# A decoder layer on eight cores: routing gates in a tensor of their own, normed rows stored at once as 4096 B rows, and the experts' next row tile transposed two steps ahead

**Profiler page.** One profiled execution on the slowest core, in us unless ns is written; L12 is line 12 of the kernel. 1 busy time (PEld: TensorE's weight loads), 2 busy tenths in 40 slices (PEclk: granted clock), 3 DMA queues, 4 the chain that ended last, 5 costly groups with the idle time before them and its releaser, 6 DMA issues. The chain is left out here.

```text
span 1655.9 us, 26240 instructions; the slowest of 8 cores (1604.0 to 1655.9 us)
## 1 busy us (share of the span) xinstructions
PE 1164.7 (70%) x9952; PEld 760.1 (46%) x9952; DVE 960.2 (58%) x1908; ACT 802.7 (48%) x1501; POOL 722.2 (44%) x825
## 2 busy tenths in 40 slices
PE   1878898898847777777777776676350486767684
PEld 0444444444436666676667665354250132323232
DVE  0788888888835666666676664474250243434344
ACT  0444444444447777777777775221110253536354
POOL 2445545445445545556565561356140232324241
PEclk9999999999869999999999999788655698989797
DMA  9954435552355654543446210777959115251510
GB/s 153 159 110 95 87 76 105 98 95 60 66 86 81 93 77 81 91 76 74 77 79 92 58 30 2 251 154 63 109 67 47 45 51 199 60 206 62 192 50 29
DMA packets 120350, 152.60 MB, mean 92 GB/s; under 512 B 59677, under 2 KB 93598, under 8 KB 118688
## 3 DMA queue, kind: packets, MB, share of 16 engines
q0 software_dynamic: 39616, 80.04, 25.1%
q1 hardware_dynamic: 80608, 70.89, 23.8%
HBM read 265.98 MB, written 59.42 MB: 197 GB/s over the span
## 5 line engine op out<-in xcount | busy, mean ns | idle before, releaser
L86 PE MATMUL ps<-yT,W 128*128 128x512 bf16 (+2 forms) x1280 | 250.3, 350 | 41.0 <-DMA W<-w_mix 41.0
L103 DVE SCALAR_TENSOR_TENSOR AC<-RAW,cw,AC 128x512 f32<-128x512 f32 (+1 forms) x288 | 252.6, 877 | 10.2
L86 PE MATMUL ps<-qT,kT 128*128 128x256 bf16 x576 | 149.6, 285 | 104.8 <-ACT PT L92 103.2
L86 PE MATMUL ps<-we,xT 128*128 128x512 bf16 x608 | 164.4, 420 | 83.3 <-DMA we<-s_we,wu 48.2
L92 ACT ACTIVATE PT<-ps 128x512 bf16<-128x512 f32 x288 | 171.1, 594 | 54.5 <-PE ps L86 52.2
L86 PEld LDWEIGHTS ps<-yT,W 128*128 128x128 bf16 x1280 | 121.1, 100 | 129.8 <-DMA W<-w_mix 36.7
L1880 POOL DMA_INDIRECT we<-s_we,wu x76 | 78.1, 1027 | 209.9 <-PE ps L86 185.9
L106 DVE CAST B<-ps 128x512 bf16<-128x512 f32 x128 | 88.1, 688 | 122.7 <-PE ps L86 122.5
L86 PEld LDWEIGHTS ps<-we,xT 128*128 128x128 bf16 x608 | 59.0, 105 | 175.8 <-DMA we<-s_we,wu 47.6
L103 DVE SCALAR_TENSOR_TENSOR he<-sg,X,ps 128x256 bf16<-128x256 f32 x76 | 35.8, 471 | 178.4 <-ACT sg L92 178.4
L86 PE MATMUL ps<-biasT,ident_bf 128*128 128x256 bf16 x512 | 132.0, 283 | 0.0
(11 more groups left out here) (275 smaller groups left out, 2769.2 us busy)
## 6 DMA issues: line engine op xcount, KB each, us to landing
s_we<-w_e POOLq DMA_DIRECT2D x48, 512.0 KB, 6.6
s_h<-HR SPq DMA_DIRECT2D x16, 576.0 KB, 29.3
yT<-xT POOLq DMA_DIRECT2D x8, 1024.0 KB, 14.6
Pbc<-s_P SPq DMA_DIRECT2D x32, 256.0 KB, 5.6
xt<-x_own SPq DMA_DIRECT2D x16, 512.0 KB, 6.7
we<-s_we SPq DMA_DIRECT2D x12, 512.0 KB, 6.9
W<-w_mix POOLq DMA_DIRECT2D x4, 1280.0 KB, 51.2
s_k<-OUT SPq DMA_DIRECT2D x32, 128.0 KB, 2.4
```

Of the source, the lines that this page charges most:

```text
L86: return self.put(self.e.matmul(out, lhsT=lhsT, rhs=rhs, start=start, stop=stop, **k))
L103: return self.put(self.e.scalar_tensor_tensor(out=out, in0=in0, scalar=scalar, in1=in1, op0=op0, op1=op1))
```

**Old kernel.**

- time, median of 3 runs: 1666.26 us (1647.63 to 1695.13)
- the profiled execution's own time: 1657.46 us
- its span, slowest core (core 1): 1655.9 us
- spans of the 8 cores: 1604.0 to 1655.9 us
- PE, DVE, ACT, POOL busy: 70%, 58%, 48%, 44%
- core 1, 1100 to 1240 us: PE busy, DMA share, GB/s, granted clock: 80.43 us, 0.84, 98, 0.67
- core 1, 1240 to 1298 us: the same: 0.29 us, 0.74, 36, 0.50
- core 1, 1298 to 1656 us: the same: 249.93 us, 0.32, 103, 0.88

**Task.**

```python
mix = jnp.einsum('btc,cd->btd', jnp.concatenate([y_dn, y_mb], axis=-1), w_out[l])
h = layer_norm(DEEPNORM_ALPHA * x + mix, ln1_g[l], ln1_b[l])
ffn = hierarchical_moe(h, ...)          # x of shape (4, 4096, 1024) float32
x = layer_norm(DEEPNORM_ALPHA * h + ffn, ln2_g[l], ln2_b[l])

# hierarchical_moe: softmax over 4 groups, top 1; softmax over its 4 experts, top 2
weights = pg * (pe / jnp.sum(pe, axis=-1, keepdims=True))
gates = ...                             # (tokens, 16), two nonzero in each row
for e in range(16):
    he = jax.nn.silu(xt @ w_gate[e]) * (xt @ w_up[e])       # 1024 -> 256
    y = y + gates[:, e:e + 1] * (he @ w_down[e])            # 256 -> 1024
```

**Change tried.** The row buffers lose their 128 extra columns, so that a row of s_h is 4096 B. The gates go to a buffer GR and from there, once for every four tiles, to a tensor s_g of 16 floats a token. A row tile is stored as soon as GpSimd has finished it, three steps after its projection and not ten, with 5 row buffers where there were 12. SyncE issues the gates' store and the row's store ahead of the load of the x tile of the same step. The experts' stage gathers from s_h and s_g into two buffers, which is one indirect DMA more for each row tile. It casts a row tile five steps ahead of its first use (before: three), and transposes it and evicts it ahead of the third expert of the tile before (before: ahead of its own first expert).

```diff
--- before.py
+++ after.py
@@ -156,7 +156,8 @@
     C.s_z = nc.dram_tensor('s_z', [NT_OWN, 128, 512], BF16).ap()
     C.s_we = nc.dram_tensor('s_we', [NEXP * 128, 6144], BF16).ap()
     C.s_wo = nc.dram_tensor('s_wo', [128, 8, D], BF16).ap()
-    C.s_h = nc.dram_tensor('s_h', [TOWN, ROW], F32).ap()
+    C.s_h = nc.dram_tensor('s_h', [TOWN, D], F32).ap()
+    C.s_g = nc.dram_tensor('s_g', [TOWN, GCOLS], F32).ap()
     C.s_id = nc.dram_tensor('s_id', [4 * TOWN, 1], F32).ap()
     C.s_P = nc.dram_tensor('s_P', [NTL, 512], F32).ap()
     C.s_G = nc.dram_tensor('s_G', [NTL, 512], F32).ap()
@@ -1344,11 +1345,11 @@
 
 
 NTILE = 19
-ROW = 1152
+GCOLS = 16
 NX = 6
 WPIECE = 2048
 FAR = 1048576.0
-NHR = 12
+NHR = 5
 M_I, M_P, M_GOFF, M_K, M_TID, M_E4, M_G16 = 0, 19, 20, 36, 100, 116, 120
 M_COLS = 124
 
@@ -1386,7 +1387,8 @@
     tri = sb('rtri', [128, 128], BF16)
     ones = sb('rones', [128, 128], BF16)
     xt = [sb('xt%d' % i, [128, D], F32) for i in range(3)]
-    HR = [sb('HR%d' % i, [128, ROW], F32) for i in range(NHR)]
+    HR = [sb('HR%d' % i, [128, D], F32) for i in range(NHR)]
+    GR = sb('GR', [128, NT_OWN, GCOLS], F32)
     hT = [sb('h32T%d' % i, [128, 8, 128], F32) for i in range(2)]
     st = [sb('st%d' % i, [128, 2, 6], F32) for i in range(2)]
     mv = [sb('mv%d' % i, [128, 2], F32) for i in range(2)]
@@ -1418,7 +1420,7 @@
     ld_x = [sig('o_x%d' % i, 16) for i in range(3)]
     st_h = [sig('o_sth%d' % i, 16) for i in range(NHR)]
     sc_i = [sig('o_sci%d' % i, 16) for i in range(2)]
-    ld_id, st_pad = sig('o_ids', 16), sig('o_pad', 16)
+    ld_id, st_pad, st_g = sig('o_ids', 16), sig('o_pad', 16), sig('o_stg', 16)
     N = NT_OWN
 
     with nc.Block() as block:
@@ -1550,9 +1552,7 @@
                 then(dve.stt(s4['den'][:], SEC, 1.0, s4['s1'][:], ALU.add, ALU.mult), 'den', b)
                 then(dve.put(e.reciprocal(out=s4['den'][:], in_=s4['den'][:])), 'rc', b)
                 then(dve.tt(GT[:], E2[:], KP[:], ALU.mult), 'GT', b)
-                for j in range(4):
-                    H = HR[(4 * b + j) % NHR]
-                    vec.inc(dve.ts(H[:, D:D + 4], GT[:, j, :], s4['den'][:, j:j + 1], ALU.mult), 'row', b, j)
+                vec.inc(dve.tt(GR[:, 4 * b:4 * b + 4, 0:4], GT[:], w4(s4['den'][:]), ALU.mult), 'gates', b)
                 dve.wait_ge(products, 'rank', b)
                 then(dve.tt(RK[:], bank(7)[:, 0:16].rearrange("p (a b) -> p a b", a=4), K[:, M_GOFF:M_GOFF + 16].rearrange("p (a b) -> p a b", a=4), ALU.add), 'RK', b)
                 then(dve.tt(RK[:], RK[:], OH[:], ALU.mult), 'rk2', b)
@@ -1563,9 +1563,8 @@
 
             vec.inc(dve.memset(ones[:], 1.0), 'ones')
             vec.inc(dve.memset(idt[:], FAR), 'idt0')
-            for i in range(NHR):
-                ins = dve.memset(HR[i][:, D + 4:ROW], 0.0)
-            vec.inc(ins, 'hr0')
+            vec.inc(dve.memset(GR[:], 0.0), 'gr0')
+            dve.wait_ge(vec, 'gr0')
             dve.wait_ge(ld['moe'], 0)
             for step in range(N + 5):
                 t = step
@@ -1686,12 +1685,15 @@
             ld['rb'].inc(sp.dma(rb[:], C.d_rb), 0)
             sp.wait_ge(pol, 'pad')
             st_pad.inc(sp.dma(C.s_id.rearrange("(p i) o -> p (i o)", p=128), pad[:]), 0)
-            for t in range(1, N + 10):
-                q = t - 10
-                if q >= 0:
+            for t in range(1, N + 5):
+                q = t - 3
+                if 0 <= q < N:
                     sp.wait_ge(pol, 'h', q)
-                    sp.wait_ge(vec, 'row', q // 4, q % 4)
                     st_h[q % NHR].inc(sp.dma(C.s_h[q * 128:(q + 1) * 128, :], HR[q % NHR][:]), q)
+                if q % 4 == 1 and q > 4:
+                    b = q // 4 - 1
+                    sp.wait_ge(vec, 'gates', b)
+                    st_g.inc(sp.dma(C.s_g[b * 512:(b + 1) * 512, :].rearrange("(t p) g -> p t g", p=128), GR[:, 4 * b:4 * b + 4, :]), b)
                 if t >= N:
                     continue
                 if t >= 3:
@@ -1706,6 +1708,7 @@
             sp.wait_ge(ld['g2'], 0)
             sp.wait_ge(ld['b2'], 0)
             sp.wait_ge(ld['we'], 11)
+            sp.wait_ge(st_g, 3)
             for q in range(N - NHR, N):
                 sp.wait_ge(st_h[q % NHR], q)
             sp.flush()
@@ -1718,7 +1721,8 @@
     sb = lambda name, shape, dt: es.enter_context(nc.sbuf_tensor(name, shape, dt))
     bank = lambda i: C.ps[:, i * 512:(i + 1) * 512]
     bank_bf = lambda i: C.ps_bf[:, i * 1024:(i + 1) * 1024]
-    X = [sb('X%d' % i, [128, ROW], F32) for i in range(NX)]
+    X = [sb('X%d' % i, [128, D], F32) for i in range(NX)]
+    XG = [sb('XG%d' % i, [128, GCOLS], F32) for i in range(NX)]
     Xb = [sb('Xb%d' % i, [128, D], BF16) for i in range(2)]
     xT = [sb('xT%d' % i, [128, 8, 128], BF16) for i in range(2)]
     sg = [sb('sg%d' % i, [128, DEXP], F32) for i in range(2)]
@@ -1731,9 +1735,12 @@
     products, evac, vec, pol = sig('e_products'), sig('e_act'), sig('e_vec'), sig('e_pool')
     ld_x = [sig('e_x%d' % i, 16) for i in range(NX)]
     ld_w = [sig('e_w%d' % i, 16) for i in range(4)]
+    ld_g = [sig('e_g%d' % i, 16) for i in range(NX)]
     st_o = [sig('e_o%d' % i, 16) for i in range(NX)]
     S = [(i, x) for i in range(NTILE) for x in range(4)]
     N = len(S)
+
+    TURN = {max(0, 4 * i - 2): i for i in range(NTILE)}
 
     with nc.Block() as block:
         @block.tensor
@@ -1743,13 +1750,15 @@
                 k = s + 1
                 if k < N:
                     i, x = S[k]
-                    if x == 0:
+                    if k in TURN:
+                        i = TURN[k]
                         pe.wait_ge(evac, 'Xb', i)
                         if i >= 1:
                             pe.wait_ge(evac, 'xT', i - 1)
                         for c in range(8):
                             ins = pe.tr(bank_bf(6)[:, c * 128:(c + 1) * 128], Xb[i % 2][:, c * 128:(c + 1) * 128], C.ident_bf[:])
                         products.inc(ins, 'xT', i)
+                    i, x = S[k]
                     pe.wait_ge(ld_w[x], i)
                     if k >= 2:
                         pe.wait_ge(vec, 'he', k - 2)
@@ -1780,16 +1789,16 @@
         @block.scalar
         def _(e):
             act = Eng(e)
-            for s in range(-3, N + 6):
-                if (s + 3) % 4 == 0 and 0 <= (s + 3) // 4 < NTILE:
-                    i = (s + 3) // 4
+            for s in range(-5, N + 6):
+                if (s + 5) % 4 == 0 and 0 <= (s + 5) // 4 < NTILE:
+                    i = (s + 5) // 4
                     act.wait_ge(ld_x[i % NX], i)
                     if i >= 2:
                         act.wait_ge(products, 'xT', i - 2)
                     evac.inc(act.act(Xb[i % 2][:], X[i % NX][:, 0:D], AF.Copy), 'Xb', i)
                 k = s + 1
-                if 0 <= k < N and S[k][1] == 0:
-                    i = S[k][0]
+                if k in TURN:
+                    i = TURN[k]
                     act.wait_ge(products, 'xT', i)
                     if i >= 2:
                         act.wait_ge(products, 'gu', 4 * (i - 2) + 3)
@@ -1819,20 +1828,22 @@
         def _(e):
             dve = Eng(e)
             for i in range(NX):
+                dve.memset(XG[i][:], 0.0)
                 vec.inc(dve.memset(X[i][:], 0.0), 'X0', i)
             for s in range(-1, N + 7):
                 k = s + 1
                 if 0 <= k < N:
                     i, x = S[k]
-                    dve.wait_ge(ld_x[i % NX], i)
+                    dve.wait_ge(ld_g[i % NX], i)
                     if k >= 2:
                         dve.wait_ge(products, 'tr', k - 2)
                     dve.wait_ge(evac, 'sg', k)
-                    vec.inc(dve.stt(he[k % 2][:], sg[k % 2][:], X[i % NX][:, D + x:D + x + 1], bank(4 + k % 2)[:, DEXP:2 * DEXP], ALU.mult, ALU.mult), 'he', k)
+                    vec.inc(dve.stt(he[k % 2][:], sg[k % 2][:], XG[i % NX][:, x:x + 1], bank(4 + k % 2)[:, DEXP:2 * DEXP], ALU.mult, ALU.mult), 'he', k)
                 if (s - 4) % 4 == 0 and 0 <= (s - 4) // 4 < NTILE:
                     i = (s - 4) // 4
                     p = i % 2
                     R = X[i % NX]
+                    dve.wait_ge(ld_x[i % NX], i)
                     dve.wait_ge(products, 'd', 4 * i + 3)
                     dve.wait_ge(evac, 'Xb', i)
                     for half in range(2):
@@ -1872,6 +1883,8 @@
                 pool.flush()
                 ld_x[i % NX].inc(e.indirect_dma_start(out=X[i % NX][:], out_offset=None, in_=C.s_h,
                                                      in_offset=bass.IndirectOffsetOnAxis(ap=C.ids[:, i:i + 1], axis=0), bounds_check=bound, oob_is_err=False), i)
+                ld_g[i % NX].inc(e.indirect_dma_start(out=XG[i % NX][:], out_offset=None, in_=C.s_g,
+                                                      in_offset=bass.IndirectOffsetOnAxis(ap=C.ids[:, i:i + 1], axis=0), bounds_check=bound, oob_is_err=False), i)
 
             def weights(i, x):
                 if i >= 1:
```

**Effect.** The kernel now needs 0.76% more time.

The changed kernel takes 1672.41 us (median of 20 runs, 1662.28 to 1712.56), the kernel before 1672.6 us (20 runs in the same comparison, 1647.63 to 1719.63). The ratio is 1.0076, 95% interval 1.0039 to 1.0112: slower by three quarters of a per cent, where 100 us less was forecast. Some executions take longer, often with four of the cores at a lower granted clock: times here are medians over all runs, ratios leave such runs out, and of the profile with the loads first only cores 4 to 7, which kept their clock, are read.

What follows compares the result with a forecast made beforehand. The output stage was taken as bound by its stores to s_h. An experts' gather 85 us earlier and 15 us from the experts' stage gave 1666 - 85 - 15 = 1566 us, range 1535 to 1615.

Steps and rivals of the forecast that it cites:

- the row of 4608 B, and the bunching of four stores: Output stage: stores of 4608 B rows, bunched by four, land in 29.3 us; 4096 B rows alone in under 8 us.
- the last row tile is done at 1067 + 15 x 6.2 = 1160, plus 20 us: Output stage: GpSimd keeps 6.2 us a row tile, ending tile 15 at about 1160 us plus some 20 us.
- from the end of that tile to the experts' first gather 31 us: End of output stage: of 76.5 us before, some 45 are drained backlog, so 31 remain; gather at about 1212 us.
- turning the experts' next row tile two steps ahead: Experts' stage: TensorE's 35.1 us of waits for the evicted transpose go; counted as 1 us a tile, 15 us in all.
- the second gather costs GpSimd 1.3 us a tile off the path: Experts' stage: the additional gather for each row tile takes GpSimd 1.3 us, off the path.
- The slower case as it was named: Output stage: stores slow at any row size compete with x loads; stage ends near 1325 us, total 1680; slower chance 0.02.

**Why the prediction was wrong.**

The prediction was 1566 us, faster by 100 us; the kernel measured 1672.41 us against 1672.6 us, ratio 1.0076 (1.0039 to 1.0112). Two things make up the miss, and both lie in the output stage, whose row loop normalizes, scales and stores 16 row tiles on each core.

The main cause of the measured outcome: SyncE issues its DMAs in program order, and in the changed kernel the load of each tile of x stands behind the store of the row three steps back and, once in four tiles, behind the store of the gates. VectorE waits 100 to 119 us a core for x where it waited 26 to 46 us, and the row loop of the slowest core grew from 154.1 to 204.2 us. That is more than the experts' stage gained (16 us on the slowest cores, 20 us in the median). With the loads issued first and nothing else changed the kernel took 1644.03 us, where the kernel before took 1676.06 us beside it.

And the forecast gain could not come from the row size: what made the DMA engines slow in this stage were not the rows of 4608 B but the scatters of 4 B token numbers, which both kernels have. With these scatters moved behind the last row tile the changed kernel took 1621.52 us, and with both edits 1596.36 us, beside the same 1676.06 us.

- **Step: the row of 4608 B, and the bunching of four stores, is why a store takes 29.3 us to land; a row of 4096 B on its own lands in under 8 us. This is the step that failed.** With 4608 B rows put back into the changed kernel it took 1676.24 us, where the kernel before took 1676.06 us beside it. The changed kernel itself stores 4096 B rows one tile at a time, and behind the first scatter two of its stores on core 4 took 31.6 us all the same. The price of 29.3 us was the median of one core over the whole stage; on cores 0, 3 and 7 of the same execution it was 7.8, 11.7 and 8.8 us. The comparison that carried the step, 29.3 us for these stores against 3.4 us for the stores to the output, set two stages side by side that differ in more than row size. The trace of the kernel before held the counter-evidence: on core 1 the first two stores of 4608 B rows landed in 3.5 and 7.8 us, the fourth, issued 1.2 us ahead of the first scatter of token numbers (1116.56 us), in 46.7 us, and the twelve behind 1140 us in 40.0 us. A cause that was there all along can't explain a change in the middle of the stage. Nor do the row loop's engines wait for a store anywhere in that trace: what VectorE waited for was x, 43.1 us for the last three loads, all issued behind the first scatter.
- **What holds instead: scatters of 4 B elements.** In a kernel whose row loop had no other scatters, 16 scatters of 4 B elements into a tensor that nothing reads gave 1648.98 us, and 16 scatters of 512 B elements by the same positions on the same chip 1594.75 us. A 512 KB store landed in 39.9 us beside the first and in 2.7 us beside the second.
- **Step: the last row tile is done at 1067 + 15 x 6.2 = 1160, plus 20 us.** It was done at 1271 us on the slowest core. The sum supposed fast DMA, and it sized the new place of the x loads at two waits behind the gates. The wait behind the normed row, at every step, was not counted: ten waits and 111.1 us on that core. With loads first and scatters last the same tile is done at 1171 to 1189 us, so the arithmetic on GpSimd's pace was sound, and both of its conditions were unmet.
- **Step: from the end of that tile to the experts' first gather 31 us, with the backlog of stores drained.** It was 51.9 us on the slowest core (76.5 us before). With the loads first and all scatters moved there it is 47 to 71 us: GpSimd waits 17 to 32 us for the last scatter to land, though the stores landed in 3 to 4 us, so the wait was never a backlog of stores alone.
- **Step: turning the experts' next row tile two steps ahead gives 1 us a tile, 15 us in all.** The changed kernel gained 15.9 us on the slowest core and 19.8 us in the median of the cores. That the size came out is in part luck, as two terms inside it were off and cancelled: the turn alone, on the kernel before, shortened the experts' stage by about 29 us (357.7 to 328.7 us, on two chips).
- **Step: the second gather costs GpSimd 1.3 us a tile off the path.** GpSimd issues the expert weights too, in the same order, and with the gates split the stage took 332.7 and 337.7 us on the chip where it took 328.7 us with the turn alone, so 4 to 9 us longer. That the gather is the whole of that was not tried by itself.
- **The slower case as it was named:** x loads competing with stores from the first tile, the stage ending near 1325 us, 1680 us in all. The gather went out at 1323.32 us and the time was 1672.41 us, but that the numbers agree is chance. With the scatters moved away the same loads and stores were fast on all eight cores; what came were late loads, on top of the slow stretches that were there before. The slower side had a chance of 0.02, and the outcome within 2% one of 0.05, beside 0.93; a case that stood in the diff as a plain reordering of waits on SyncE deserved far more.

**What to carry to other kernels.**

When a transfer is slow, plot its landing time over the stage, on several cores, before naming its size as the cause: a store that lands in 8 us first and in 40 us later isn't slow because of its rows, and whatever began in between is the suspect. On an engine that issues its DMAs in program order, a store that waits for late work must stand behind the loads that early work needs; here that order alone was worth 25 to 28 us. Scatters of 4 B elements belong where no other transfer is wanted: moved out of the row loop they gave 47 to 51 us. Scatters of 512 B elements in their place cost nothing, so widening them may help too; with the real token numbers that was not tried.

**What the runs showed of the hardware.**

Two things were not expected. Sixteen scatters of 128 elements of 4 B, 8 KB in all on a core, took the average time of a packet of 4096 or 4608 B from 0.19 us to 0.4 to 0.8 us over some 100 us, while the DMA engines read as busy and mostly moved under 70 GB/s. The average hides which packets are slow: on every core, 1140 to 1240 us, half of the packets kept to 0.18 us or less, one in 14 to one in 6 took over 1 us, and the longest took 8 to 18 us.

The other is that a core need not issue such scatters itself. In the kernel before, core 5 issued its first one at 1120.8 us, but its 116 packets of this size from 1110 to 1115 us already took 0.96 us on average, when other cores, the first at 1103.3 us, had begun theirs. With the 512 B scatters in the row loop, core 4 issued its first 4 B scatter at 1198.0 us, and 13 packets from 1190 to 1195 us took 9.2 us on average, when other cores, the first at 1172.3 us, had begun theirs. Each core's time is counted from its own start, so the order across cores is not exact, and no run had a single core scattering alone.

The Trainium skill ("Trainium Kernel Development and Optimization", Key Constraints) says that DMAs issued from the SyncE, ScalarE and GpSimd queues run on the same 16 engines and interleave; the trace agrees, as packets of SyncE's queue stretch when GpSimd's scatters are out. The last paragraph's packets, slow ahead of the core's own scatters, are not explained by that. Whether it is the small element, its closeness to its neighbours in s_id, or the number of cores doing it at once that counts was not separated.
